# A decoder layer whose down projection starts right behind the last up matmul, with rounded-weight products issued first in every slot

### What is the reference?

```python
def _swiglu(x, w_gate, w_up, w_down):
    return (jax.nn.silu(x @ w_gate) * (x @ w_up)) @ w_down

def _compress(t, pos, w1, w2):
    ...
    blk = blk.reshape(blk.shape[:3] + (CMP_BLOCK * HEAD_DIM,))
    return jax.nn.gelu(blk @ w1) @ w2

def reference(...):
    ...
        h = _layer_norm(DEEPNORM_ALPHA * h + 0.5 * _swiglu(h, ffn1_w_gate[l], ffn1_w_up[l], ffn1_w_down[l]),
                        ln_ffn1_g[l], ln_ffn1_b[l])
        mix = _mixer(h, w_in[l], ...)
        h = _layer_norm(DEEPNORM_ALPHA * h + mix, ln_mix_g[l], ln_mix_b[l])
        h = _layer_norm(DEEPNORM_ALPHA * h + 0.5 * _swiglu(h, ffn2_w_gate[l], ffn2_w_up[l], ffn2_w_down[l]),
                        ln_ffn2_g[l], ln_ffn2_b[l])
```

### What does the change do?

Within a slot, TensorE waits for `w_hi` and issues all eight products with it, then waits for `w_lo` and issues the four products with that; the slots of the compression are treated in the same manner. The down projection is no loop any more on TensorE, ScalarE and VectorE. Its slots follow the last up slot with no filler between, the transposes of the last hidden chunk stand behind its slots 3 and 4, and its last two slots of the first chunk wait for them. In the second network the split of the last four slots by token tile is kept in the last chunk alone. The warm-up ahead of a layer norm's end has 20 matmuls of 512 columns in place of 10 of 512 and 20 of 256.

```diff
@@ -43,8 +43,8 @@
 
 OUT_PIECES = ((0, 1024), (0, 512), (512, 1280), (1280, D))
 
-WARM_START, WARM_H = 2, 4
-WARM_LN = ((COLS, 10), (TOKENS, 20))
+WARM_START = 2
+WARM_LN = 20
 ALPHA = 2.0 ** 0.25
 EPS = 1e-5
 
@@ -419,17 +419,18 @@
         def multiply_slot(pe, a_hi, a_lo, kt0, pair, first, last, n0, i, per, s, tiles=range(TILES)):
 
             r = (n0 + s) % RING
+            outs = [(k, tile) for k in range(SLOT_KT) for tile in tiles]
+            pe.wait_ge(hi_done, i * per + (n0 + s + 1))
+            for k, tile in outs:
+                o, at = acc[:, 2 * pair + tile, :], slice(tile * P, (tile + 1) * P)
+                hi = w_hi[:, r, k * COLS:(k + 1) * COLS]
+                nc.tensor.matmul(o, a_hi[:, kt0 + k, at], hi, start=first and k == 0, stop=False)
+                nc.tensor.matmul(o, a_lo[:, kt0 + k, at], hi, start=False, stop=False)
             pe.wait_ge(lo_done, i * per + (n0 + s + 1))
-            for k in range(SLOT_KT):
-                hi = w_hi[:, r, k * COLS:(k + 1) * COLS]
+            for k, tile in outs:
+                o, at = acc[:, 2 * pair + tile, :], slice(tile * P, (tile + 1) * P)
                 lo = w_lo[:, r, k * COLS:(k + 1) * COLS]
-                for tile in tiles:
-                    o = acc[:, 2 * pair + tile, :]
-                    ah = a_hi[:, kt0 + k, tile * P:(tile + 1) * P]
-                    al = a_lo[:, kt0 + k, tile * P:(tile + 1) * P]
-                    nc.tensor.matmul(o, ah, hi, start=first and k == 0, stop=False)
-                    nc.tensor.matmul(o, ah, lo, start=False, stop=False)
-                    mm = nc.tensor.matmul(o, al, hi, start=False, stop=last and k == SLOT_KT - 1)
+                mm = nc.tensor.matmul(o, a_hi[:, kt0 + k, at], lo, start=False, stop=last and k == SLOT_KT - 1)
             if TILES - 1 in tiles:
                 mm.then_inc(slots_used, 1)
             elif last:
@@ -690,13 +691,10 @@
 
             def down(f):
 
-                if f == 0:
-                    with act.Fori(0, 2) as i:
-                        for s in range(2 * DOWN_SLOTS):
-                            round_slot(act, down_slot[0], i, 2 * DOWN_SLOTS, s + 3)
-                else:
-                    for s in range(3, OUT_CHUNKS * DOWN_SLOTS):
-                        round_slot(act, down_slot[1], 0, 0, s)
+                for s in range(OUT_CHUNKS * DOWN_SLOTS + (3 if f == 0 else 0)):
+                    round_slot(act, down_slot[f], 0, 0, s)
+                    if s in (5, 6):
+                        round_h(f, GU_CHUNKS, s - 5)
 
             def layer_norm_act(which):
 
@@ -711,10 +709,6 @@
             gu_chunk(0, 0, True)
             with act.Fori(1, GU_CHUNKS) as i:
                 gu_chunk(0, i, False)
-            for s in range(3):
-                round_slot(act, down_slot[0], 0, 0, s)
-            for half in range(2):
-                round_h(0, GU_CHUNKS, half)
             down(0)
 
 
@@ -799,10 +793,6 @@
             gu_chunk(1, 0, True)
             with act.Fori(1, GU_CHUNKS) as i:
                 gu_chunk(1, i, False)
-            for s in range(3):
-                round_slot(act, down_slot[1], 0, 0, s)
-            for half in range(2):
-                round_h(1, GU_CHUNKS, half)
             down(1)
 
             for tile in range(TILES):
@@ -911,7 +901,7 @@
             def last_chunk_tile(tile):
 
                 if tile == 0:
-                    dve.wait_ge(tile0_full, OUT_CHUNKS)
+                    dve.wait_ge(tile0_full, 1)
                 else:
                     dve.wait_ge(slots_used, down_slot[1] + OUT_CHUNKS * DOWN_SLOTS)
                 c, at, n = OUT_CHUNKS - 1, slice(tile, tile + 1), 3 + tile
@@ -940,24 +930,20 @@
                 add_chunk(None, 0, c, 1.0, 8, tail_slot + 6 * OUT_CHUNKS, o_acc)
 
             def down(f):
-                if f == 1:
-                    dve.wait_ge(resid_ready, 2)
-                else:
-                    wait_filled(dve, T[("x", 0, 7)])
-
-                    with dve.Fori(0, 2) as i:
-                        for s in range(2 * DOWN_SLOTS):
-                            split_slot(dve, down_slot[0], i, 2 * DOWN_SLOTS, s + 3)
-                            if s % DOWN_SLOTS == DOWN_SLOTS - 1:
-                                add_chunk(0, i, s // DOWN_SLOTS, FFN_UNIT, DOWN_SLOTS, down_slot[0], down_acc[0])
-                    return
-
-                for i in range(2):
-                    for s in range(2 * DOWN_SLOTS):
-                        if i * 2 * DOWN_SLOTS + s + 3 < OUT_CHUNKS * DOWN_SLOTS:
-                            split_slot(dve, down_slot[1], i, 2 * DOWN_SLOTS, s + 3)
-                        if s % DOWN_SLOTS == DOWN_SLOTS - 1 and (i, s) != (1, 2 * DOWN_SLOTS - 1):
-                            add_chunk(1, i, s // DOWN_SLOTS, FFN_UNIT, DOWN_SLOTS, down_slot[1], down_acc[1])
+
+                n_slots = OUT_CHUNKS * DOWN_SLOTS
+                for s in range(n_slots + 3):
+                    if s < n_slots or f == 0:
+                        split_slot(dve, down_slot[f], 0, 0, s)
+                    if s == 1:
+                        up_half(f, GU_CHUNKS)
+                    if s in (5, 6):
+                        split_h(f, GU_CHUNKS, s - 5)
+                    c, end = divmod(s - 3, DOWN_SLOTS)
+                    if end == DOWN_SLOTS - 1 and c >= 0 and not (f == 1 and c == OUT_CHUNKS - 1):
+                        if c == 0 and f == 1:
+                            dve.wait_ge(resid_ready, 2)
+                        add_chunk(None, 0, c, FFN_UNIT, DOWN_SLOTS, down_slot[f], down_acc[f])
 
             def layer_norm(which):
 
@@ -980,11 +966,6 @@
             gu_chunk(0, 0, True)
             with dve.Fori(1, GU_CHUNKS) as i:
                 gu_chunk(0, i, False)
-            up_half(0, GU_CHUNKS)
-            for s in range(3):
-                split_slot(dve, down_slot[0], 0, 0, s)
-            for half in range(2):
-                split_h(0, GU_CHUNKS, half)
             down(0)
 
 
@@ -1290,11 +1271,6 @@
             gu_chunk(1, 0, True)
             with dve.Fori(1, GU_CHUNKS) as i:
                 gu_chunk(1, i, False)
-            up_half(1, GU_CHUNKS)
-            for s in range(3):
-                split_slot(dve, down_slot[1], 0, 0, s)
-            for half in range(2):
-                split_h(1, GU_CHUNKS, half)
             down(1)
 
 
@@ -1338,10 +1314,9 @@
 
             def warm_rounded():
 
-                for cols, n in WARM_LN:
-                    for _ in range(n):
-                        nc.tensor.matmul(bank[:, 3, 0:cols], act_lo[:, 0, 0:P],
-                                         act_hi.rearrange("p k n -> p (k n)")[:, 0:cols], start=True, stop=True)
+                for _ in range(WARM_LN):
+                    nc.tensor.matmul(bank[:, 3, :], act_lo[:, 0, 0:P], act_hi[:, 0:2, :].rearrange("p k n -> p (k n)"),
+                                     start=True, stop=True)
 
             def first_chunk(f, n0, c0):
 
@@ -1405,23 +1380,18 @@
                 gu_chunk(f, 0, True)
                 with pe.Fori(1, GU_CHUNKS) as i:
                     gu_chunk(f, i, False)
-                for half in range(2):
-                    h_task(f, GU_CHUNKS, half)
-                wait_moved(pe, T[("setup",) if f == 0 else ("x", 1, 6)])
-                keep_warm(WARM_H, 2)
-                for half in range(2):
-                    wait_moved(pe, T[("h", f, GU_CHUNKS - 1, half)])
-                with pe.Fori(0, 2) as i:
-                    for c in range(2):
-                        wait_acc_free(pe, down_acc[f], i, 2, c)
-
-
-                        whole = DOWN_SLOTS - RING * f
-                        steps = [(s, range(TILES)) for s in range(whole)]
-                        steps += [(s, (tile,)) for tile in range(TILES) for s in range(whole, DOWN_SLOTS)]
-                        for s, tiles in steps:
-                            multiply_slot(pe, hT_hi, hT_lo, 2 * s, (down_acc[f] + c) % 2, s == 0, s == DOWN_SLOTS - 1,
-                                          down_slot[f], i, 2 * DOWN_SLOTS, c * DOWN_SLOTS + s, tiles)
+                for c in range(OUT_CHUNKS):
+                    wait_acc_free(pe, down_acc[f] + c, 0, 2, 0)
+                    whole = DOWN_SLOTS - (RING if f == 1 and c == OUT_CHUNKS - 1 else 0)
+                    steps = [(s, range(TILES)) for s in range(whole)]
+                    steps += [(s, (tile,)) for tile in range(TILES) for s in range(whole, DOWN_SLOTS)]
+                    for s, tiles in steps:
+                        if c == 0 and s in (DOWN_SLOTS - 2, DOWN_SLOTS - 1):
+                            wait_moved(pe, T[("h", f, GU_CHUNKS - 1, s - DOWN_SLOTS + 2)])
+                        multiply_slot(pe, hT_hi, hT_lo, 2 * s, (down_acc[f] + c) % 2, s == 0, s == DOWN_SLOTS - 1,
+                                      down_slot[f], 0, 0, c * DOWN_SLOTS + s, tiles)
+                        if c == 0 and s in (3, 4):
+                            h_task(f, GU_CHUNKS, s - 3)
 
             ffn(0)
```

(18 more changed lines are left out.)

### Where does the old version spend its time?

The page is one execution under the profiler, slowest core; times in us unless marked ns, Lnnn a source line. Parts: engine busy times, 40 slices in busy tenths (PEclk is TensorE's granted clock), DMA queues, the critical chain, the costliest instruction groups (busy, mean ns, idle before and its releaser), DMA issues.

```text
span 2279.2 us, 27824 instructions
## 1 busy us (share of the span) xinstructions
PE 2241.2 (98%) x10329; PEld 1853.2 (81%) x10329; DVE 1236.9 (54%) x1203; ACT 955.9 (42%) x1095; POOL 15.8 (1%) x16
## 2 busy tenths in 40 slices
PE   9999999999999999999999999999999999999997
PEld 7888888878888788888888888877888888878886
DVE  5555545544444566666655466656554555544445
ACT  4344444433333544444344444454443444433333
POOL 0000000000000010000000000000000000000001
PEclk9999999999999999999999999999999999999999
DMA  7656555655555566555455556555655565566663
GB/s 264 200 184 190 180 188 188 200 169 192 194 192 193 149 182 201 168 164 167 144 165 154 173 176 219 188 167 174 196 184 184 184 202 185 183 214 194 193 193 128
DMA packets 221174, 419.73 MB, mean 184 GB/s; under 512 B 14896, under 2 KB 23856, under 8 KB 220336
## 3 DMA queue, kind: packets, MB, share of 16 engines
q1 hardware_dynamic: 221104, 418.78, 58.2%
HBM read 416.63 MB, written 2.10 MB: 184 GB/s over the span
## 4 chain that ended last, share of the span: by engine, by line
PE 96%; DVE 2%; ACT 1%; issue 1%; DMA 0%; ACTq 0%; SPq 0%; DVEq 0%
PE acc L430 30%; PE acc L432 30%; PE acc L431 30%; PE bank L465 1%; PE bank L1590 1%; DVE w_lo L416 1%; PE bank L1543 1%; PE bank L1438 0%; PE bank L1564 0%; PE acc L1640 0%; PE acc L1641 0%; PE acc L1642 0%; PE bank L1547 0%; ACT affine L684 0%; DMA raw<-in_ffn_w_gate_dram 0%
## 5 line engine op out<-in xcount | busy, mean ns | idle before, releaser
L416 DVE TENSOR_TENSOR w_lo<-raw,w_hi 128x1024 fp32r<-128x1024 f32 x776 | 936.0, 1224 | 597.7 <-ACT w_hi L411 589.7
L411 ACT ACTIVATE w_hi<-raw 128x1024 fp32r<-128x1024 f32 x776 | 810.4, 1058 | 861.6 <-PE acc L432 814.2
L430 PE MATMUL acc<-w_hi,act_hi 128*128 128x512 f32 x2240 | 890.1, 397 | 8.2 <-DVE act_lo L879 5.1
L432 PE MATMUL acc<-w_hi,act_lo 128*128 128x512 f32 x2240 | 875.0, 391 | 0.0
L431 PE MATMUL acc<-w_lo,act_hi 128*128 128x512 f32 x2240 | 873.8, 390 | 0.0
L430 PEld LDWEIGHTS acc<-w_hi,act_hi 128*128 128x128 f32 x2240 | 421.4, 188 | 96.2 <-DVE act_lo L879 8.2
L432 PEld LDWEIGHTS acc<-w_hi,act_lo 128*128 128x128 f32 x2240 | 421.0, 188 | 90.0
L431 PEld LDWEIGHTS acc<-w_lo,act_hi 128*128 128x128 f32 x2240 | 421.8, 188 | 83.5
L430 PE MATMUL acc<-w_hi,hT_hi 128*128 128x512 f32 x704 | 274.1, 389 | 1.0 <-DVE hT_lo L868 1.0
L432 PE MATMUL acc<-w_hi,hT_lo 128*128 128x512 f32 x704 | 273.9, 389 | 0.0
L431 PE MATMUL acc<-w_lo,hT_hi 128*128 128x512 f32 x704 | 273.9, 389 | 0.0
(11 more groups left out here) (195 smaller groups left out, 814.0 us busy)
## 6 DMA issues: line engine op xcount, KB each, us to landing
raw<-in_ffn_w_gate_dram SPq DMA_DIRECT2D x176, 512.0 KB, 4.5
raw<-in_ffn_w_up_dram SPq DMA_DIRECT2D x176, 512.0 KB, 4.4
raw<-in_ffn_w_down_dram SPq DMA_DIRECT2D x176, 512.0 KB, 4.2
raw<-in_w_in_dram SPq DMA_DIRECT2D x176, 512.0 KB, 3.7
raw<-in_w_o_dram SPq DMA_DIRECT2D x32, 512.0 KB, 5.0
raw<-in_w_branch_a_dram SPq DMA_DIRECT2D x16, 512.0 KB, 5.2
raw<-in_cmp_k_w_dram SPq DMA_DIRECT2D x8, 512.0 KB, 4.2
raw<-in_cmp_v_w_dram SPq DMA_DIRECT2D x8, 512.0 KB, 4.6
```

The source lines that it names most:

```text
L411: nc.scalar.activation(w_hi[:, r, :], raw[:, r, :], ACT.Copy).then_inc(hi_done, 1)
L416: nc.vector.tensor_tensor(w_lo[:, r, :], raw[:, r, :], w_hi[:, r, :].bitcast(F32), ALU.subtract).then_inc(lo_done, 1)
L430: nc.tensor.matmul(o, ah, hi, start=first and k == 0, stop=False)
L432: mm = nc.tensor.matmul(o, al, hi, start=False, stop=last and k == SLOT_KT - 1)
```

### How long did it take before?

| | before |
|---|---|
| time, median of three (lowest to highest) | 2280.49 us (2279.94 to 2280.91) |
| the profiled execution: its time, its span | 2280.99 us, 2279.2 us |
| TensorE busy, share of the span | 2241.2 us, 98% |
| VectorE busy, ScalarE busy | 1236.9 us (54%), 955.9 us (42%) |
| one `w_lo` subtraction (776 of them), one `w_hi` rounding (776) | 1224 ns, 1058 ns |
| chain of waits, share on TensorE | 96% |
| HBM traffic over the span | 184 GB/s |
| granted TensorE clock, mean | 0.995 |

### What did the forecast say?

The prediction took TensorE, busy for 98% of the span, to bound the kernel. From 2280.5 us it took 11.2 for the two transitions and 1.5 for the order inside a slot: 2267.8 us, between 2262 and 2273 us.

### Faster or slower?

Change in run time: -0.69%.

The kernel takes 2265.41 us (2264.64 to 2266.39, four runs) where the kernel before takes 2280.22 us beside it: 14.8 us less, a ratio of 0.9931 with a 95% interval of 0.992 to 0.9943. The profiled execution after took 2265.77 us, with a span of 2264.0 us. The mean granted clock is 0.995 in the profiled executions of both kernels.

A forecast was written before the change was run, and what follows sets the result against it.

The forecast's parts named there:

- The transitions: Between up and down projection: 6.48 us lost less 0.89 for eight transposes, so 5.6 us back each, 11.2 us for two.
- The order inside a slot: Rounded-weight products first hide part of the subtraction where TensorE waits for it, 5.5 us in the compression: 1.5 us gained.
- feed limits them: The compression's slots are short and limited by the feed, so only 1.5 us of 5.5 us of waits was taken.
- The strongest way to a slower kernel: Second wait in each of 776 slots breaks overlap of weight load and product by 0.09 us: 70 us lost, 2338 us.
- The warm-up: Matmuls ahead of a layer norm's end: the same number of columns as before, so no term in the forecast time.

### Why was the prediction right, and where a term was too small?

The forecast was 2267.8 us, between 2262 and 2273, and 2265.41 us were measured: the side and the range held, and one of the two gains was too small by more than half.

**The main cause** is that TensorE no longer waits for the last hidden columns between up and down projection. Before, 6.7 us passed from the start of the last up product to that of the first down product, in each of the two networks; after, 0.23 and 0.22 us. With this move and the new warm-up, and the old order of products, the kernel took 2269.29 us against 2280.22, 10.9 of the 14.8 us.

**The transitions, forecast at 11.2 us: right.** The forecast took all but one pitch of the gap as free and set aside 0.89 us for each transition's eight transposes, put between slots. The traces show 13.0 us less gap (6.72 - 0.23 and 6.71 - 0.22) and 0.8 us more in each of the two down projections, 11.3 us net. That the first transition is like the second also held.

**What the gap was made of.** The sum lumped the wait for the hidden tile, the transposes, the fillers and the last wait, and did not need their shares. A reader could take the fillers for the cost, as they fill over half of the gap. Without them, and all else as before, the first down product came no earlier (6.67 us), TensorE idled for 3.88 us, and the kernel took 2285.33 us, 5.1 more than before. By its rows the length of the gap is set by VectorE, which writes the hidden product (1.22 us) and three remainders of down weights (3.49 us) before it splits the last hidden columns (1.28 us), with no idle time between; no run changed that order. The change gains because it gives TensorE independent work, the down slots whose hidden columns were ready long before, and not because it drops work.

**The order inside a slot, forecast at 1.5 us: too small.** With this order alone the kernel took 2276.37 us, 3.9 us less than before, and the two traces with it show 4.0 and 4.1 us less from the compression to the first branch product. The mis-sized term looked at the compression's 5.5 us of waits for remainders only. It left out 2.1 us in two waits of the mixer's full slots, which are gone after: there eight products of 0.23 us, 1.8 us of work, stand between the rounded weights and the remainder, more than the subtraction's 1.22 us. The stretch behind the compression is 2.3 us shorter, and stays as long as before or longer when the order is changed in the compression alone. The compression itself became 1.7 us shorter at a granted clock of 0.91 before and 0.90 after, so the 1.5 us, a guess and no sum, came near for it. Its waits fell from 5.5 to 3.4 us (1.8 + 1.6). The "feed limits them" of the forecast is half right: one wait has moved to the rounded weights, which the first product of a slot needs in any order, and it remains. ScalarE, which rounds them, had stood idle for 2.8 us just before, for a tile of the compression that VectorE writes, so the order of its work seems to set this wait; no run tests that.

**The strongest way to a slower kernel**, a loss of 0.09 us at the second wait in each of 776 slots, did not occur: the products on both sides of the new wait start 0.22 us apart, and from the first product of the second network to its last up product 492.1 us pass before and after. The Trainium skill says, under "TensorE: Matmul & The Clock Gate", in the section "Step-by-step: what each phase is for", that TensorE loads the next stationary operand while a matmul runs and that the matmuls stay in order. The trace agrees as to the loading, since the pitch across the new wait is that of products with no wait between them.

**The warm-up** was taken as neutral. The stretch from its start to the first mixer product is 0.2 us shorter, which no run isolates; it is so with the new warm-up in either order of products, and not with the old one.

**The sum** of the two parts, measured apart, is 10.9 + 3.9 = 14.8 us. The intervals are 6.6 to 14.1 and 1.6 to 5.9 us, so that it fits to a tenth is luck, and the times alone leave room for an interaction of a few us. The traces show none: with the old order the first down product follows as closely (0.23 us), and with the old transition the mixer gains as much (4.0 us).

### What carries over to other kernels?

Filler work hides a gap on the bounding engine from its busy share. Such a gap is found by measuring from the last useful product to the next, and it is closed by independent work that is ready, not by deleting the filler. Where an operand is made in two steps, issue all products that need the first step ahead of those that need the second. Here that cost nothing visible where the feed was ahead, and the waits for the second step shrank from 7.6 to 1.8 us, while 1.6 us came back as a wait for the first step. When such a gain is sized, list the waits of the whole span by what ended them, and not those of the stretch with the longest alone. Before a stretch of one trace is set against another, compare their granted clocks: here the compression in its old order took 36.3 us at a mean of 0.91 and 34.9 us at 0.95.

### What did the runs show of the hardware that was not expected?

A gap of 3.9 us on TensorE behind a long busy stretch was followed by products at half pace: with the fillers left out, starts 0.43 us apart in place of 0.23, at a granted clock of 0.50, the lower of its two levels (1.2 and 2.4 GHz), from 510 to 512 us and from 2025 to 2031 us. It was back at 1.00 from 513 and from 2032 us, after TensorE had gone on with down products. The Trainium skill says, under "TensorE: Matmul & The Clock Gate", in the section "What's actually happening", that the clock is passed at half rate unless activity releases it; these rows agree. The fall had been thought possible; that the cost was not the same at the two transitions was not expected. The trace without fillers falls behind that of the kernel before by 1.4 us in the down projection of the first network and by 2.6 us in that of the second, though the idle time was 3.89 and 3.88 us. Seven products ran at the slow pace in the first and thirteen in the second, at some 0.2 us lost with each, which accounts for both; why the clock stayed low for longer in the second stays open.
